# One x update, not two to three, between a chunk's scaled value and its low part

### What does this kernel compute?

```python
def rmsnorm(x, g):
    xf = x.astype(jnp.float32)
    y = xf * lax.rsqrt(jnp.mean(xf * xf, axis=-1, keepdims=True) + NORM_EPS)
    return (y * g.astype(jnp.float32)).astype(x.dtype)

def trunk_layer(x, mod, lp, row, col, ctx):
    sh1, sc1, g1, sh2, sc2, g2 = jnp.split(mod[:, None, :], 6, axis=-1)
    h = rmsnorm(x, lp['pre_mix_g']) * (1.0 + sc1) + sh1
    mix, c_kv, k_pe = token_mixing(h, lp, row, col, ctx)
    x = x + g1 * rmsnorm(mix, lp['post_mix_g'])
    h = rmsnorm(x, lp['pre_ffn_g']) * (1.0 + sc2) + sh2
    x = x + g2 * rmsnorm(conv_ffn(h, lp), lp['post_ffn_g'])
    return x, c_kv, k_pe
```

### What does the change do?

`next_h` of VectorE is rewritten. Before the loop it makes one update of x and not two, then waits for the inverse root as before. For each chunk it then makes the update of the next chunk, the low part of this chunk, and the scaled value of the next chunk, in this order, with one drain less for each chunk. The operations, their sizes and the semaphores stay the same; ScalarE's and TensorE's programs are untouched.

```diff
--- before.py
+++ after.py
@@ -1426,30 +1426,33 @@
 
             def next_h(L, n, n_inv, hx, inv):
 
+                def scaled(c):
+                    for c0, m, g in REGIONS:
+                        last = dv.scalar_tensor_tensor(out=hx[:, c % 2, c0:c0 + m], in0=x[:, c, c0:c0 + m], scalar=mod_a[:, c, g:g + 1],
+                                                       in1=inv[:, c0:c0 + m], op0=ALU.mult, op1=ALU.mult)
+                    last.then_inc(t_ready, 1)
+
+                def low_part(c):
+
+                    dv.wait_ge(hi_ready, n * DC + c + 1)
+                    for c0, m, g in REGIONS:
+                        last = dv.scalar_tensor_tensor(out=h_lo[:, c, c0:c0 + m], in0=hx[:, c % 2, c0:c0 + m],
+                                                       scalar=mod_b[:, c, g:g + 1], in1=h_hi[:, c, c0:c0 + m],
+                                                       op0=ALU.add, op1=ALU.subtract)
+                    last.then_inc(h_ready, 1)
+
                 dv.wait_ge(inv_ready, n_inv - 1)
                 update_x(0)
                 dv.drain()
-                update_x(1)
-                dv.drain()
                 dv.wait_ge(inv_ready, n_inv)
-                for c in range(DC + 1):
-                    if c < DC:
-                        for c0, m, g in REGIONS:
-                            last = dv.scalar_tensor_tensor(out=hx[:, c % 2, c0:c0 + m], in0=x[:, c, c0:c0 + m], scalar=mod_a[:, c, g:g + 1],
-                                                           in1=inv[:, c0:c0 + m], op0=ALU.mult, op1=ALU.mult)
-                        last.then_inc(t_ready, 1)
-                    if c + 2 < DC:
-                        update_x(c + 2)
-                        dv.drain()
-                    if c >= 1:
-
-                        dv.wait_ge(hi_ready, n * DC + c)
-                        for c0, m, g in REGIONS:
-                            last = dv.scalar_tensor_tensor(out=h_lo[:, c - 1, c0:c0 + m], in0=hx[:, (c - 1) % 2, c0:c0 + m],
-                                                           scalar=mod_b[:, c - 1, g:g + 1], in1=h_hi[:, c - 1, c0:c0 + m],
-                                                           op0=ALU.add, op1=ALU.subtract)
-                        last.then_inc(h_ready, 1)
+                scaled(0)
+                for c in range(DC):
+                    if c + 1 < DC:
+                        update_x(c + 1)
+                    low_part(c)
                     dv.drain()
+                    if c + 1 < DC:
+                        scaled(c + 1)
 
             def block_src(s, b):
```

### Where does the old version spend its time?

The page is one execution under the profiler, slowest core; times in us unless marked ns, Lnnn a source line. Parts: engine busy times, 40 slices in busy tenths (PEclk is TensorE's granted clock), DMA queues, the critical chain, the costliest instruction groups (busy, mean ns, idle before and its releaser), DMA issues.

```text
span 2629.4 us, 44700 instructions
## 1 busy us (share of the span) xinstructions
PE 2378.7 (90%) x14854; PEld 2202.1 (84%) x14854; DVE 1830.6 (70%) x2422; ACT 563.6 (21%) x1165; POOL 1328.9 (51%) x1254
## 2 busy tenths in 40 slices
PE   5897889999988999999969889899999799999996
PEld 5894448999987899999969745699999699999986
DVE  7658765543588888976683786555536898988566
ACT  1203432011132111123221144410112211111232
POOL 1459313556552656565535771165565346656552
PEclk9998999999998999999979989999999799999998
DMA  5210002334331323322202101143333223323221
GB/s 217 57 57 13 29 21 90 97 117 122 103 113 29 118 91 104 112 69 68 71 28 89 35 11 40 32 125 97 116 122 96 67 81 97 119 84 100 72 65 52
DMA packets 100493, 212.02 MB, mean 81 GB/s; under 512 B 10208, under 2 KB 17824, under 8 KB 100384
## 3 DMA queue, kind: packets, MB, share of 16 engines
q1 hardware_dynamic: 83680, 149.01, 19.1%
q10 hardware_dynamic: 16704, 61.64, 6.6%
HBM read 207.69 MB, written 2.92 MB: 80 GB/s over the span
## 4 chain that ended last, share of the span: by engine, by line
PE 53%; DVE 19%; DVEq 17%; issue 5%; ACT 4%; DMA 2%; POOL 1%; ACTq 1%; POOLq 0%; SPq 0%
PE ps L538 32%; PE ps L882 8%; DVEq L1808 4%; DVEq L1392 4%; DVE ada_part L1389 3%; PE ps L754 3%; DVEq L1814 3%; PE ps L558 2%; PE ps L700 2%; DVE x L1413 1%; DVEq L1663 1%; DVE up_y L1806 1%; DVE yb L1411 1%; PE ps L571 1%; PE ps L730 1%
## 5 line engine op out<-in xcount | busy, mean ns | idle before, releaser
L475 POOL TENSOR_SCALAR w_hi<-w_raw 128x512 fp32r<-128x512 f32 x552 | 379.6, 688 | 1154.3 <-PE ps L538 228.2
L479 POOL TENSOR_TENSOR w_lo<-w_raw,w_hi 128x512 fp32r<-128x512 f32 (+2 forms) x576 | 777.7, 1352 | 83.1 <-issue 5.0
L538 PE MATMUL ps<-h_hi,w_hi 128*128 128x320 f32 x2688 | 623.3, 313 | 31.2 <-POOL w_lo L479 31.2
L538 PE MATMUL ps<-h_lo,w_hi 128*128 128x320 f32 x2688 | 617.6, 311 | 0.0
L538 PE MATMUL ps<-h_hi,w_lo 128*128 128x320 f32 x2688 | 616.9, 311 | 0.0
L538 PEld LDWEIGHTS ps<-h_hi,w_hi 128*128 128x128 f32 x2688 | 452.1, 190 | 37.1 <-POOL w_lo L479 35.6
L538 PEld LDWEIGHTS ps<-h_hi,w_lo 128*128 128x128 f32 x2688 | 453.8, 190 | 0.0
L538 PEld LDWEIGHTS ps<-h_lo,w_hi 128*128 128x128 f32 x2688 | 453.5, 190 | 0.0
L1389 DVE SCALAR_TENSOR_TENSOR ada_part<-ada_raw,cond,ada_part 128x384 f32<-128x384 f32 x448 | 341.3, 803 | 17.1
L1811 DVE SCALAR_TENSOR_TENSOR up_y<-up_x,par,up_y 128x644 f32<-128x644 f32 x176 | 213.0, 1250 | 13.9 <-issue 12.7
L1831 DVE TENSOR_TENSOR a_lo<-act,a_hi 128x640 fp32r<-128x640 f32 x80 | 127.6, 1599 | 103.0 <-ACT a_hi L1265 99.6
(11 more groups left out here) (260 smaller groups left out, 3739.3 us busy)
## 6 DMA issues: line engine op xcount, KB each, us to landing
w_raw<-in_w_lin_dram SPq DMA_DIRECT2D x360, 256.0 KB, 2.6
ada_raw<-in_w_ada_dram ACTq DMA_DIRECT2D x32, 1536.0 KB, 6.7
w_raw<-in_w_merge_dram SPq DMA_DIRECT2D x144, 256.0 KB, 2.7
ada_pre<-in_w_ada_dram ACTq DMA_DIRECT2D x4, 2048.0 KB, 18.3
w_raw<-in_w_merge_dram SPq DMA_DIRECT2D x48, 128.0 KB, 2.0
pw<-in_w_pair_dram SPq DMA_DIRECT2D x8, 640.0 KB, 3.9
x<-in_x_dram ACTq DMA_DIRECT2D x8, 320.0 KB, 14.9
out_y_dram<-x SPq DMA_DIRECT2D x8, 320.0 KB, 2.2
```

Source lines behind the costliest of these rows:

```text
L475: pool.tensor_scalar(w_hi[:, s, 0:n * P], raw, 1.0, 0.0, ALU.mult, ALU.add)
L479: last = pool.tensor_tensor(w_lo[:, s, part], w_raw[:, s, part], w_hi[:, s, part], ALU.subtract)
L538: last = pe.matmul(ps[:, 2 * s + j, 0:HALF], w, a[:, j * HALF:(j + 1) * HALF], start=(k == 0 and i == 0), stop=(k == total - 1 and i == 2))
```

### How long did it take before?

| | |
|---|---|
| time, median of 3 (lowest to highest) | 2626.18 us (2625.48 to 2629.01) |
| span of the profiled execution | 2629.4 us |
| PE busy (TensorE matmul) | 2378.7 us, 90% |
| DVE busy (VectorE) | 1830.6 us, 70% |
| POOL busy (GpSimd) | 1328.9 us, 51% |
| ACT busy (ScalarE) | 563.6 us, 21% |
| chain that ended last | PE 53%, DVE 19%, DVEq 17%, issue 5%, ACT 4%, DMA 2% |

### What happened to the run time?

The edit hardly moved the run time (+0.26%).

| | before | after |
|---|---|---|
| median (lowest to highest), 7 runs each | 2627.62 us (2625.48 to 2630.62) | 2634.98 us (2633.18 to 2636.73) |
| ratio, 95% interval | | 1.0026 [1.0016, 1.0037] |
| span of the profiled execution | 2629.4 us | 2631.4 us |

The medians are 7.4 us apart, and 2631.8 us was predicted. The ratio is not the quotient of the two medians: by it the change costs 6.8 us. For the later runs, differences in us are worked out from the ratio. The two profiled executions differ by only 2.0 us, because the execution profiled of before was a long one (the times after are 1.8 us above their spans, which would make it 2631.2 us, above all seven) and the one of after is the shortest of its seven. So stages are compared by stretches within a trace, and totals by the timed runs.

What follows compares the result with a forecast made beforehand. It took VectorE's last low part as deciding: 2 x (0.9 - 0.2) + 2 x (1.7 + 0.9 - 0.2) = +6.2 us, about 0.6 us absorbed, forecasting 2631.8 us, 8 times in 10 between 2625.0 and 2636.0.

Steps and rivals of the forecast that it cites:

- most of the cost arises in the second norms: Predicted sum: 2 x (0.9 - 0.2) us for first norms, 2 x (1.7 + 0.9 - 0.2) us for second norms.
- The last low part counts, not the first: At each norm, VectorE's later last low part sets the end; an earlier first one only lengthens TensorE's wait for weights.
- The first low part: VectorE's first low part was to come 4.6 us earlier in first norms, 2.9 us in second norms.
- The idle time for the inverse root: In each layer's second norm, VectorE was to idle about 1.7 us until ScalarE had copied the inverse root.
- The uncovered last conversion: At every norm, ScalarE's 1.01 us conversion of the last chunk loses its cover, costing about 0.9 us.
- The drains: Fewer drains on VectorE were to give back perhaps 0.2 us a norm.
- the first norms, predicted 0.7 us late each: Each layer's first norm: 0.9 us for the uncovered conversion less 0.2 us for drains.
- The second norm's lateness: Each layer's second norm: 1.7 us for the inverse root plus 0.9 for the conversion, less 0.2 for drains.
- What was absorbed: The up projection after the second norm was to absorb some of the summed lateness, say 0.6 us.

### Why was the prediction right, point by point?

**The main cause.** The change is slower because VectorE, whose end of a norm the next stage depends on, now idles for two waits that its operations used to cover. In the second norm of each layer VectorE now idles 1.75 us for the inverse root, which one update used to cover, and 1.09 us for ScalarE's conversion of the last chunk. It ends that norm 3.1 and 1.9 us later, and in layer 0 the up projection gets a weight split 1.5 us later for it. With both places covered again in all four norms (update 1 ahead of the wait for the inverse root, the last scaled value ahead of the low part of chunk 6), and the first product of the second norms still 3.0 us ahead of where it had been, the loss was gone: ratio 1.0001 [0.9991, 1.0011], against 1.0026 [1.0016, 1.0037] for the change and 1.0020 [1.0010, 1.0030] for it when run again. That most of the cost arises in the second norms, as was predicted, isn't shown: the new order there alone cost 2.6 us (ratio 1.0010 [0.9999, 1.0021]), in the first norms alone 1.3 us (1.0005 [0.9994, 1.0015]), and neither is clear of none. That VectorE's lateness behind the second norm can reach the end is shown: with the old order kept and only VectorE made later there, by 8.4 and 8.0 us at the first convolution, the kernel took 10.0 us longer, though mainly by a wait for one of VectorE's sums that the change doesn't have.

**The last low part counts, not the first.** This was the core of the prediction, and it held: bringing the first low part forward would win nothing, ending the last one later would cost. The first low part came 3.9 and 4.7 us earlier in the first norms (predicted 4.6) and 3.2 us earlier in the second (predicted 2.9). No time came of it; where the first product stayed early and the two waits were covered, the ratio was 1.0001. After the first norm of layer 1 TensorE waited 4.5 us for split weights where it had waited 1.5. After the second norm, one of TensorE's waits for split weights in the up projection of layer 0 ended 2.40 us later than before in the trace; by 0.86 us the norm had already begun later, and 1.54 us arose in it. The waits on the way were unchanged: VectorE's convolution, ScalarE's release of the slot, GpSimd's split, TensorE.

**The idle time for the inverse root**, predicted 1.7 us in the second norms, was 1.75. In the first norms it was put at nothing, and in layer 0 it was 0.98. **The uncovered last conversion**, predicted 0.9 us more idle, was 1.09 against 0.16, so 0.9.

**The drains were mis-sized.** The prediction gave them 0.2 us a norm. Outside the two long stretches, VectorE's gaps in the second norm of layer 0 add up to 1.2 us, where they had been 2.4. An update used to be followed by a gap of about 0.15 us (811.68 to 811.83 us) and now the low part's record begins 0.09 us before the update's ends. So about 1.2 us was saved. This is the main reason why the first norms, predicted 0.7 us late each, ended 0.4 us late and 0.6 us early; the wait of 0.98 us for the inverse root in layer 0 explains most of the difference between the two. With the new order in the first norms alone the ratio was 1.0005 [0.9994, 1.0015]: no cost that can be told from none.

**Operations that take longer were missed.** The second norm's lateness was predicted as 2.4 us a layer and was 3.1 and 1.9, in spite of the gaps saved. VectorE was busy there for 35.9 us instead of 34.4 in layer 0, and 34.9 instead of 34.7 in layer 1. One split more of GpSimd begins within the norm, six instead of five, in both layers; with both waits covered there were six too, and VectorE was busy for 34.8 and 34.7 us. So the number of splits alone doesn't give the 1.5 us of layer 0, and what does isn't shown beyond single collisions. An update's operation of 0.82 us took 1.92 when it began at 831.32 us, behind a split that ran from 830.75 to 832.56 us. The Trainium skill, page "SBUF — State Buffer", section "Who interferes with whom", says that a VectorE instruction with two SBUF inputs contends with a GpSimd instruction that reads SBUF, and that the later one is blocked until the first has finished; the trace agrees for this pair, since 0.82 us counted from the split's end is close to where the operation ended, 833.24 us.

**What was absorbed was put in the wrong place.** The prediction let the up projection absorb 0.6 us. The sums just before it did: in layer 0 they took 8.48 us instead of 10.03, and a split of GpSimd that had fallen among them (840.16 to 841.57 us) now ran almost wholly ahead of them (840.21 to 841.51 us, the sums from 841.35 us). At the first convolution 1.5 and 1.0 us of the lateness were left, and the start of the down projection was 1.1 and 2.2 us later.

**What stays open.** The parts don't add up to the change. By the ratios, the new order in the second norms alone cost 2.6 us and in the first norms alone 1.3 us, together 3.9, against 6.8 and 5.3 us for the change in its two sessions. The intervals overlap (the change's lower ends are 4.2 and 2.6 us), so the sum isn't contradicted, but 1.4 to 2.9 us have no stage that shows them. The granted clock may have a part in it: its mean over the timed runs was 0.953 and 0.954 for the kernel before, 0.951 and 0.952 for the change. It isn't the whole cause, since with both waits covered it was 0.952 too and the loss was gone. The good agreement of the total with the prediction is in part luck: the saved drains and the longer operations, mis-sized or missed, pulled against each other, and what VectorE's lateness in the trace leaves at the first convolution, 1.5 and 1.0 us, is less than half of what the change cost.

**A half repair.** With the last scaled value put ahead of the low part of chunk 6, and the wait for the inverse root left, the ratio was 1.0019 [1.0009, 1.0029]. It removed one idle stretch and made another on TensorE: a wait of 3.60 us, after which the granted clock stood at 0.50 for 6 us.

### What carries over to other kernels?

Before bringing a first result forward, look whether the consumer's first start or the producer's last operation sets the next stage; here the producer went straight on to work that released the consumer's weights, so its end counted and the consumer's 3 to 5 us did not. An operation that seems to stand in the way of the first result may be covering a wait for another engine, so count the idle time that opens at both ends of the pipeline when it is moved. Then put such operations back under the waits first, and shorten only what is left.

### What did the runs show of the hardware that had not been expected?

- Dropping the drain behind an update moved VectorE's next operation by about 0.24 us (from a gap of 0.15 us to an overlap of 0.09 us), though the operations stayed the same.
- Making VectorE later shortened what came behind: in layer 0 fourteen summing operations took 10.03 us before, and 8.48 and 8.47 us when they began 3.1 and 9.9 us later, counted from the norm's first update. Before, a split of GpSimd (840.16 to 841.57 us) fell among them.
- A single wait of 3.60 us of TensorE, in the middle of a product that had run at a granted clock of 1.00, was followed by 0.50, the lower level of 1.2 GHz, from 835 to 841 us; in the change, whose waits between chunks there were at most 1.7 us, it stayed at 1.00 from 825 to 843 us. A wait of 5.8 us, in the kernel where VectorE alone was made later, was followed by 0.50 as well.
